# A decoder trunk's opening: where the first gating groups and the key groups stand

## The diff under test

The two u groups of the first tile are computed right behind its keys, ahead of the second tile's statistics; the two of the second tile behind the second tile's keys; those of the third behind the third's. The u slab is issued without a wait, the second x tile is issued once the second key slab has landed (before: the first), and the slabs from the fourth on once the last quarter of the second x tile has landed (before: the slabs from the third on once the third quarter of the third tile had). ScalarE calls a small exponential behind each pair of gelus, VectorE norms the first tile's keys ahead of the second tile's h, and the transposes and copies of the keys move with them.

```diff
--- before.py
+++ after.py
@@ -139,7 +139,7 @@
             self.blocks[3] = [0]
         us = [(g, t) for g in range(8) for t in range(self.nt)]
         if l == 0:
-            self.early, self.middle, self.late = [(0, 0), (0, 1)], [(1, 0), (1, 1)], [(0, 2), (1, 2)]
+            self.early, self.middle, self.late = [(0, 0), (1, 0)], [(0, 1), (1, 1)], [(0, 2), (1, 2)]
             us = us[6:]
             beside, drain = {0: 2, 1: 2, 2: 2}, ((1, 1, 2), (1, 1, 2), (1, 0, 3))
         else:
@@ -298,7 +298,7 @@
         init = (0, "mix")
 
         def init_stats(t):
-            self.take((*init, t, "st"), Ring([7]))
+            self.take((*init, t, "st"), Ring([(7, 7, 7, 3)[t]]))
             for c in range(NCH if t < 3 else 4):
                 ring = self.first_sq if t < 3 else self.sq
                 ring.take((*init, t, c))
@@ -323,18 +323,19 @@
         if l == 0:
             init_stats(0)
             kv_group(0, [0, 1, 2])
+            us(L.early, Ring([3, 5]))
             init_stats(1)
-            kv_group(1, [3, 5, 6])
+            kv_tr(0)
+            kv_group(1, [0, 1, 2])
             init_stats(2)
-            kv_tr(0)
-            kv_group(2, [0, 1, 2])
+            us(L.middle, Ring([6, 3]))
+            kv_group(2, [5, 7, 6])
             init_stats(3)
-            us(L.early, Ring([7, 3]))
+            us(L.late[:1], Ring([3]))
             kv_tr(1)
-            us(L.middle, Ring([5, 6]))
+            us(L.late[1:], Ring([0]))
+            kv_group(3, [2])
             kv_tr(2)
-            us(L.late, Ring([7, 3]))
-            kv_group(3, [2])
         else:
             kv_group(0, [0, 1, 2])
             for i in range(3):
@@ -689,16 +690,17 @@
             if l == 0:
                 init_stats(0)
                 kv_group(L, 0)
+                us(L, L.early)
                 init_stats(1)
+                kv_tr(L, 0)
                 kv_group(L, 1, {2 + i: (2, [2 * i, 2 * i + 1]) for i in range(8)})
-                kv_tr(L, 0)
+                us(L, L.middle)
                 kv_group(L, 2, {4: (3, [0, 1, 2]), 9: (3, [3])})
-                us(L, L.early)
+                us(L, L.late[:1])
                 kv_tr(L, 1)
-                us(L, L.middle)
+                us(L, L.late[1:])
+                kv_group(L, 3)
                 kv_tr(L, 2)
-                us(L, L.late)
-                kv_group(L, 3)
             else:
                 kv_group(L, 0)
                 for i in range(3):
@@ -907,6 +909,10 @@
                 e.activation(out=Pb[P.P.slot[pname]], in_=pv2(name), func=AF.Exp, scale=0.125).then_inc(
                     *C.up("act_done", ("bank", name), ("Pexp", pname)))
 
+            def exp_table():
+
+                e.activation(out=svt[:, 511:512], in_=epst[:, 0:1], func=AF.Exp).then_inc(*C.up("act_done"))
+
             def sinks():
                 e.wait_ge(*C["bcl", l])
                 e.activation(out=sinkf, in_=bcl[:, 256:272], func=AF.Exp).then_inc(*C.up("act_done", ("sinkf", l)))
@@ -926,26 +932,30 @@
                 sinks()
                 init_squares(1, [0, 1])
                 kv_first(0)
+                kv_rstd(0)
                 init_squares(1, [2, 3])
                 init_rstd(1)
-                kv_rstd(0)
+                gelus(L.early)
+                exp_table()
+                kv_copy(0)
                 init_squares(2)
                 init_rstd(2)
                 init_squares(3, [0, 1, 2])
                 kv_first(1)
-                kv_copy(0)
+                gelus(L.middle)
                 init_squares(3, [3])
                 init_rstd(3)
                 kv_rstd(1)
                 kv_first(2)
+                gelus(L.late[:1])
+                exp_table()
+                kv_copy(1)
                 kv_rstd(2)
-                gelus(L.early)
-                kv_copy(1)
-                gelus(L.middle)
-                kv_copy(2)
-                gelus(L.late)
+                gelus(L.late[1:])
+                exp_table()
                 kv_first(3)
                 kv_rstd(3)
+                kv_copy(2)
             else:
                 N = P.layers[0].next_norm
                 for i in range(3):
@@ -1168,14 +1178,14 @@
                 table(L, ktab, 128)
                 sink_weights(0)
                 kv_sums(L, 0)
+                kv_norms(L, 0)
                 init_h(1)
-                kv_norms(L, 0)
                 init_h(2)
                 kv_sums(L, 1)
                 kv_norms(L, 1)
+                init_h(3)
                 kv_sums(L, 2)
                 kv_norms(L, 2)
-                init_h(3)
                 kv_sums(L, 3)
                 kv_norms(L, 3)
             else:
@@ -1325,8 +1335,8 @@
         for i, s in enumerate(P.slabs):
             if i == 0:
                 e.wait_ge(*C["x", 0, 1])
-            if i == 2:
-                e.wait_ge(*C["x", 2, 2])
+            if i == 3:
+                e.wait_ge(*C["x", 1, 3])
             if i == NSL - 1:
                 e.wait_ge(*C["sqfree", (0, "mix", 2, NCH - 1)])
             if P.slab_before[s]:
@@ -1344,7 +1354,7 @@
         e.dma_start(out=cf[:], in_=cf_in[:, :]).then_inc(*C.up("cf_landed", "cf", by=16))
         for t in range(3):
             if t == 1:
-                e.wait_ge(*C["w", P.slabs[0]])
+                e.wait_ge(*C["w", P.slabs[1]])
             for qd in range(4):
                 off = (t * NCH + qd * 4) * 384
                 e.dma_start(out=R[off // 9216][:].bitcast(F32)[:, off % 9216:off % 9216 + 1536], in_=xt_in[:, off:off + 1536]).then_inc(
```

## The program it belongs to

```python
def reference(x, ...):                      # x: (4, 2048, 2048) float32, two layers
    for l in range(DEPTH):
        h = rms_norm(x, mix_norm[l])
        proj = h @ w_in[l]
        q, k, v, uv, gate_logits = jnp.split(proj, cuts, axis=-1)
        q = apply_rope(rms_norm(q.reshape(B, S, N_Q_HEADS, HEAD_DIM), q_norm[l]), cos, sin)
        k = apply_rope(rms_norm(k.reshape(B, S, N_KV_HEADS, HEAD_DIM), k_norm[l]), cos, sin)
        branch_a = sliding_window_attention(q, k, v, sinks[l]) @ w_attn_branch[l]
        branch_b = chunked_sgu(jax.nn.gelu(uv), w_spatial[l], b_spatial[l], ...) @ w_sgu_branch[l]
        gates = jax.nn.sigmoid(gate_logits)
        merged = gates[..., :D_MODEL] * branch_a + gates[..., D_MODEL:] * branch_b
        x = x + merged @ w_out[l]
        h2 = rms_norm(x, ffn_norm[l])
        x = x + (jax.nn.silu(h2 @ w_gate[l]) * (h2 @ w_up[l])) @ w_down[l]
    return x
```

## The kernel as it stood

| | us |
|---|---|
| median of 3 runs | 3488.68 |
| lowest and highest | 3487.97, 4155.71 |
| profiled execution | 3490.48 |
| its span on the slowest core | 3488.9 |
| spans of the 8 cores | 3479.3 to 3488.9 |
| TensorE busy | 3444.0 (99%) |
| VectorE busy | 996.5 (29%) |
| ScalarE busy | 616.1 (18%) |
| chain of waits: share of TensorE | 97% |

### One profiled run, no edit

The page is one execution under the profiler, slowest core; times in us unless marked ns, Lnnn a source line. Parts: engine busy times, 40 slices in busy tenths (PEclk is TensorE's granted clock), DMA queues, the critical chain, the costliest instruction groups (busy, mean ns, idle before and its releaser), DMA issues.

```text
span 3488.9 us, 48466 instructions; the slowest of 8 cores (3479.3 to 3488.9 us)
## 1 busy us (share of the span) xinstructions
PE 3444.0 (99%) x18898; PEld 1807.9 (52%) x18898; DVE 996.5 (29%) x2039; ACT 616.1 (18%) x1078; POOL 134.1 (4%) x251
## 2 busy tenths in 40 slices
PE   7999999999999999999999999999999999999999
PEld 3455556666666666666665444444444444444444
DVE  5653432224122122121126733422230211202102
ACT  4662111112000000000013742111120000000000
POOL 0000000000000000000000000000000000000000
PEclk9999999999999999999999999999999999999999
DMA  8422453363334234334345233454534533534434
GB/s 205 83 49 40 71 106 67 70 134 64 70 70 85 55 61 85 62 62 77 62 113 123 61 61 73 85 110 82 129 60 80 90 73 63 88 71 79 80 72 122
DMA packets 50045, 287.42 MB, mean 82 GB/s; under 512 B 5536, under 2 KB 6048, under 8 KB 26656
## 3 DMA queue, kind: packets, MB, share of 16 engines
q0 software_dynamic: 35280, 235.03, 37.4%
q1 hardware_dynamic: 14544, 49.29, 4.3%
HBM read 501.48 MB, written 17.83 MB: 149 GB/s over the span
## 4 chain that ended last, share of the span: by engine, by line
PE 97%; ACT 1%; DMA 1%; DVE 1%; issue 1%; SPq 0%; DVEq 0%; ACTq 0%; POOLq 0%
PE ps L590 91%; PE ps L629 2%; PE ps L598 1%; PE ps L662 1%; PE ps L744 1%; DMA sb_R<-xt 0%; PE ps L749 0%; DMA sb_wsl<-wts 0%; PE ps L721 0%; DVE sb_R L1055 0%; PE ps L776 0%; PE ps L755 0%; ACT sb_R L907 0%; ACT L907 0%; ACT L875 0%
## 5 line engine op out<-in xcount | busy, mean ns | idle before, releaser
L590 PE MATMUL ps<-sb_R,sb_wsl 128*128 128x384 bf16 (+1 forms) x12800 | 2378.4, 347 | 0.7 <-DVE sb_CR L1228 0.5
L590 PEld LDWEIGHTS ps<-sb_R,sb_wsl 128*128 128x128 bf16 x12800 | 1250.1, 98 | 1094.8 <-issue 2.0
L590 PE MATMUL ps<-sb_CR,sb_wsl 128*128 128x384 bf16 (+1 forms) x3520 | 655.7, 347 | 0.0
L590 PEld LDWEIGHTS ps<-sb_CR,sb_wsl 128*128 128x128 bf16 x3520 | 344.4, 98 | 302.6
L1302 DVE TENSOR_TENSOR sb_CR<-ps,sb_tm 128x384 bf16<-128x384 f32 (+1 forms) x220 | 134.4, 611 | 1131.0 <-PE ps L590 1131.0
L1039 ACT ACTIVATE sb_tm<-ps 128x384 f32<-128x384 f32 (+1 forms) x220 | 117.4, 533 | 1637.6 <-PE ps L590 1632.5
L1316 DVE TENSOR_TENSOR sb_R<-ps,sb_R 128x384 f32<-128x384 f32 (+1 forms) x320 | 195.5, 611 | 442.5 <-PE ps L590 393.8
L590 PE MATMUL ps<-sb_wsl,sb_R 128*128 128x512 bf16 x1088 | 255.7, 384 | 4.1 <-DMA sb_wsl<-wts 3.2
L1335 POOL DMA_DIRECT2D sb_wsl<-wts x244 | 128.8, 528 | 3294.3 <-PE ps L590 2492.7
L855 ACT ACTIVATE sb_tm<-ps 128x384 f32<-128x384 f32 (+1 forms) x160 | 85.3, 533 | 604.0 <-PE ps L590 596.7
L590 PEld LDWEIGHTS ps<-sb_wsl,sb_R 128*128 128x128 bf16 x1088 | 106.2, 99 | 127.8 <-issue 11.7
(11 more groups left out here) (84 smaller groups left out, 867.8 us busy)
## 6 DMA issues: line engine op xcount, KB each, us to landing
sb_wsl<-wts POOLq DMA_DIRECT2D x180, 1024.0 KB, 9.4
sb_wsl<-wts POOLq DMA_DIRECT2D x64, 704.0 KB, 6.7
sb_R<-xt SPq DMA_DIRECT2D x12, 768.0 KB, 13.4
sb_CR<-x SPq DMA_DIRECT2D x16, 576.0 KB, 9.1
xs<-sb_R SPq DMA_DIRECT2D x16, 576.0 KB, 9.7
sb_CR<-xs SPq DMA_DIRECT2D x16, 512.0 KB, 8.5
out<-sb_R SPq DMA_DIRECT2D x32, 256.0 KB, 2.3
sb_R<-xt SPq DMA_DIRECT2D x1, 1024.0 KB, 22.7
```

The source lines that it names most:

```text
L590: mm = e.matmul(out=pv(full)[:, 0:n], lhsT=lt, rhs=rh, start=(i == 0), stop=(i == len(pairs) - 1))
```

## Timing with the edit

Run time went up by 0.54%.

| | before | changed |
|---|---|---|
| median, us | 3488.68 | 3507.36 |
| profiled execution, us | 3490.48 | 3507.95 |
| its span on the slowest core | 3488.9 | 3506.4 |
| TensorE busy | 3444.0 | 3451.5 |
| ScalarE busy | 616.1 | 625.0 |

The changed kernel is slower: ratio 1.0054, 95% interval 1.0042 to 1.0066, that is 18.7 us. The forecast was 3495, range 3484 to 3506. Some executions of either kernel take longer with a lower granted clock on some of the cores (one of the changed kernel took 3820.8 us, with 0.90 to 0.91 on four cores), and the ratios leave them out.

The account below looks back on a forecast made before the run. TensorE, busy for 99% of the span, was taken as the bound, so only the first 110 us could move. Terms of about 0 + 4 + 4.7 - 2 gave +7 us: 3495 us, range 3484 to 3506.

Parts of the forecast that it names:

- the forecast's terms came to 4: Opening, ahead of the last block's key group: about 0 for the early u groups plus 4 us for ScalarE's work before the squares.
- they came to 2.7: Behind that key group: 4.7 us lost at the third tile's key transposes, less about 2 us back in the query steps.
- can stretch this: Slabs four and five, released before the third x tile lands, can lengthen TensorE's stop of about 4 us; no size given.
- the second tile's keys 4.3 us later, at 52.5: Opening: second x tile waits for the second key slab, then shares engines with the u slab; keys at 52.5, before 48.2.
- one slab's transfer, forecast as 6.6 us: Opening loads: the u slab, 1.05 MB at 159 GB/s, takes about 6.6 us; second x tile's last quarter some 6 us later.
- Plus or minus 1 us: TensorE's hole at the second tile: later keys eat the 5.2 us of early u groups nearly whole, net about 0.
- the norms of the third tile's keys would be bare: Third tile's key norms start only after a gelu, table load and copy, 8 us after their keys; TensorE loses 4.7 us.
- ScalarE's work ahead of the squares, "about 4 us": Before the third tile's squares: two gelus, two table loads and a key copy, 6 us; TensorE stops for about 4 us.
- The late stop, 4.7 us, of which 2 come back: Third tile's key transposes: TensorE arrives after 8.8 us, norms end at 13.5; about 2 us return in first query steps.
- no 2 us came back in the query steps: First query steps: about 2 us of the 4.7 us lost was to come back, as VectorE was the later one there.

## Afterwards

### Why the prediction was wrong

**Direction right, size short.** It said 7 us slower; the change cost 18.7 us, and the measured 3507.4 lies just outside its range. Below, "the mark" is the start of TensorE's first query transposes, a mean over the eight cores: 112.9 us before, 130.7 in the changed kernel. Of these 17.8 us, 9.9 are lost ahead of the key group of the last block, where the forecast's terms came to 4, and 7.9 behind it, where they came to 2.7.

**The main cause is the order of the loads.** With the new load order alone, and all computing as before, the kernel took 3505.7 us against 3489.2: 16.5 us. Two parts of it were told apart by a further run.

- *The slabs from the fourth on, released with the second x tile: 10 to 11 us under the old work order, 4 to 5 in the changed kernel. This is the step that failed.* The prediction said that their early release "can stretch this" and put no term for it in the sum. With the rest of the new load order but this release put back, the old work order took 3495.3 us and not 3505.7; the changed kernel with it put back took 3503.2 and not 3507.4. In the changed kernel two query slabs, not needed before 110 us, are issued at 47.5; the third x tile's last quarter lands at 69.2 where it landed at 54.0, and TensorE stands still for 5.2 us ahead of the last statistics and runs on at a lower granted clock (0.75 from 70 to 80 us). The rate was in the rows of before: while slabs were loading, the engines wrote 159 GB/s, so two slabs of 1.05 MB are 13 us of full engines (an estimate), ahead of or beside data that TensorE waits for; the third tile's h came 8.9 us later for it under the old work order (74.6 against 65.7, mean of eight cores). The Trainium skill (DMA: Bandwidth & Descriptors, Queues, rings and completion order) says that each DMA engine goes round-robin between the queues it has work for, packet by packet. The trace fits that: the third tile's last quarter, issued by 39 us on one queue, came only at 69.2 once two slabs had been issued at 47.5 on the other, while with their release put back the slabs went out at 59.1, when its third quarter had landed, and no square waited for data.
- *The u slab and the second key slab ahead of the second x tile: 5 to 6 us.* The prediction had the second tile's keys 4.3 us later, at 52.5. On single cores they came at 51.7 (changed kernel), 54.6 and 55.1 (with all the new loads and with the first half of them, under the old work order); these differ mostly by the core. Over all eight cores the second tile's h starts at 46.3 us before and at 52.9 in the changed kernel, 6.6 later. So the mechanism held, one slab's transfer, forecast as 6.6 us; that only 4.3 of it would reach the keys did not.

**"Plus or minus 1 us" for the early u groups.** They do fill the stretch from 41 to 48 (TensorE busy 5.28 of 7 us, before 3.65). Under the same new loads, the new work order reaches the last block's key group 6.2 us earlier than the old one (100.0 against 106.2), and then loses 7.9 behind it. Without the early release of the query slabs both orders reach it at 95.8, and the new one loses 7.4 behind it. The prediction saw that the norms of the third tile's keys would be bare; it did not see that the same u groups, where they stood before, had covered the whole chain of gelus and norms. With the release, ScalarE's order and the place of the transposes all mended, the changed kernel still took 3496.3 us, no better than the old work order with the same first loads (3495.3): on its slowest core 5.8 us of new stops for gelus and norms stand against 5.2 us of u groups done early. The new work order under the whole old load order was not run; there the u slab is issued only once the third quarter of the third x tile has landed.

**ScalarE's work ahead of the squares, "about 4 us".** The stop was there, 2.33 us on the slowest core, and ScalarE's work ahead of the squares took 5.2 us where 6 was said. With the gelus moved behind the squares, on top of the release put back, the third tile's h starts 4.4 us earlier (65.4 against 69.8), which is the size forecast; but a new stop of 2.32 us for a gelu follows, 1.4 us are left at the mark, and nothing measurable in the time (3503.0 against 3503.2).

**The late stop, 4.7 us, of which 2 come back.** This is TensorE's stop at the transposes of the third tile's keys, for their norms. It was 4.8 us (three waits of 1.87, 1.46 and 1.45), as forecast. What was wrong is the sign of the next term: no 2 us came back in the query steps. The first query group behind the stop took 6.26 us in place of 3.62, at a granted clock of 0.55. With the 0.9 us of the transposes themselves, which before stood ahead of the last key group, these come to 8.3 us on the slowest core, where 8.1 were lost behind that group. With the transposes moved behind the first query step the kernel took 3503.7 us, 3.7 less, and the query group took 3.61. The Trainium skill (ScalarE: Activation LUTs, What ACT_TABLE_LOAD costs) puts the load of one of ScalarE's tables at 1283 ns, and the trace agrees with 1.28; the 1.38 us of draining that it adds is not seen here, where ScalarE ends an operation at 50.82, loads from 50.84 and runs the next from 52.14.

**Did the causes add up?** Yes, by the mark. In the changed kernel, putting the release back takes 4.6 us off it, ScalarE's order 1.4 more, moving the transposes 4.2; together they take off 10.0 (130.7 to 120.7). The times say the same within their intervals: 4.2, 0.2 and 3.7 us, and 11.0 together. What is left, 7.8 us, is the second x tile behind one more slab, 5.8, and 2 us of the new work order.

### What to carry to other kernels

In a stage where the DMA engines are full, a load moved earlier is paid by whatever it is put ahead of. Price every changed wait of the loading queues, in bytes over the rate in the rows, before the work order is looked at: here the new loads under the old work cost 16.5 of the 18.7 us, and one run tells it. Work that fills one hole is taken from another place; ask what it was covering there.

### What the runs showed of the hardware

- A float32 to bfloat16 slab load and a plain float32 load fill the same engines at different rates of bytes written: in the changed kernel 165 GB/s from 27 to 34 us, when slabs were loading, and 318 from 34 to 41 with the x tile under way, at a DMA share of 1.01 and 0.98. A slab's float32 source is twice what is written, so by bytes read the two rates would be about the same, 330 and 318 (an estimate from these rows; no run varies the type).

```profile
27.00:34.00 7.00, 7.00 (x25) 2.82 (x24) 4.79 (x13) 0.22 (x1) 0.00 (x0) 1.00 1.01 165
34.00:41.00 7.00, 7.00 (x38) 3.62 (x37) 0.00 (x0) 1.76 (x4) 0.00 (x0) 1.00 0.98 318
```

- The same program comes to the same mark at times 4 to 8 us apart on the eight cores (in the kernel before from 110.9 to 115.1, with the key transposes moved behind the first query step from 121.5 to 129.8), so one core against one core misleads where 1 to 3 us are in question: the second tile's delay was 3.5 us by one core and 6.6 by the mean of eight.
- A stop of TensorE of some 5 us cost more than itself: the 16 matmuls behind it took 2.6 us more than at the full clock, at a granted clock of 0.55.
